# Gated linear attention in chunks of 128 steps instead of 64, inside a one-core encoder layer

**Trace summary.** The page is one execution under the profiler, slowest core; times in us unless marked ns, Lnnn a source line. Parts: engine busy times, 40 slices in busy tenths (PEclk is TensorE's granted clock), DMA queues, the critical chain, the costliest instruction groups (busy, mean ns, idle before and its releaser), DMA issues. The chain is left out here.

```text
span 3519.2 us, 62930 instructions
## 1 busy us (share of the span) xinstructions
PE 3420.7 (97%) x25376; PEld 3377.4 (96%) x25376; DVE 2794.7 (79%) x3531; ACT 1188.0 (34%) x1155; POOL 1971.0 (56%) x1166
## 2 busy tenths in 40 slices
PE   8999999998999999999999999999999999999996
PEld 8999999898999999999999999999999999999986
DVE  5876959624999777777777777777899899999987
ACT  3333332414222234444444444444222222232224
POOL 5453533445344577877877740000778777887741
PEclk9999999999999999999999999999999999999998
DMA  4222222653235678889989887777999999999982
GB/s 158 82 84 68 94 75 82 244 209 123 94 97 168 203 206 229 218 226 229 222 228 228 220 225 228 222 228 257 386 391 378 386 388 398 393 395 400 384 320 106
DMA packets 467695, 815.69 MB, mean 232 GB/s; under 512 B 76176, under 2 KB 373680, under 8 KB 399728
## 3 DMA queue, kind: packets, MB, share of 16 engines
q1 hardware_dynamic: 338016, 543.90, 46.8%
q0 software_dynamic: 85184, 201.75, 17.1%
q10 hardware_dynamic: 44368, 68.47, 5.3%
HBM read 740.91 MB, written 207.22 MB: 269 GB/s over the span
## 5 line engine op out<-in xcount | busy, mean ns | idle before, releaser
L640 POOL TENSOR_TENSOR wl<-wraw,wh 128x512 fp32r<-128x512 f32 x352 | 561.4, 1626 | 635.8 <-ACT wh L1169 627.9
L691 POOL DMA_INDIRECT g_scratch<-picks,g_col x384 | 629.5, 1639 | 186.0 <-issue 146.2
L1169 ACT ACTIVATE wh<-wraw 128x2048 fp32r<-128x2048 f32 x216 | 413.8, 1916 | 838.0 <-DMA wraw<-in_v_t 511.0
L1096 PE MATMUL ps<-Wh,wh 128*128 128x352 f32 x2032 | 659.0, 326 | 24.4 <-DVEq L2064 21.2
L1097 PE MATMUL ps<-Wl,wh 128*128 128x352 f32 x2032 | 656.1, 325 | 0.0
L1040 PE MATMUL ps<-xh,wl 128*128 128x272 f32 x1792 | 518.5, 289 | 0.0
L1040 PE MATMUL ps<-xl,wh 128*128 128x272 f32 x1792 | 515.5, 288 | 0.0
L1040 PE MATMUL ps<-xh,wh 128*128 128x272 f32 x1792 | 515.1, 287 | 0.3 <-DVE wl L1973 0.3
L732 PE MATMUL ps<-xh,wh 128*128 128x272 f32 x2304 | 488.3, 293 | 7.4 <-POOL xl L663 6.3
L677 POOL DMA_INDIRECT s_h<-h_scratch,s_hid x128 | 243.6, 1903 | 427.4 <-DMA h_scratch<-hb 388.7
L732 PE MATMUL ps<-xl,wh 128*128 128x272 f32 x2304 | 479.1, 289 | 0.0
(11 more groups left out here) (322 smaller groups left out, 6986.7 us busy)
## 6 DMA issues: line engine op xcount, KB each, us to landing
wraw<-in_u_t SPq DMA_DIRECT2D x128, 1024.0 KB
v_rows<-in_v_t SPq DMA_DIRECT2D x256, 512.0 KB
wraw<-in_v_t SPq DMA_DIRECT2D x128, 1024.0 KB
wraw<-in_w_in SPq DMA_DIRECT2D x40, 1024.0 KB
g_scratch<-zeros ACTq DMA_DIRECT2D x32, 704.0 KB, 6.5
h_scratch<-hb ACTq DMA_DIRECT2D x64, 352.0 KB
gt<-g_scratch SPq DMA_DIRECT2D x64, 352.0 KB
hg<-h_scratch SPq DMA_DIRECT2D x64, 352.0 KB
```

Of the source, the lines that this page charges most:

```text
L640: ins = nc.gpsimd.tensor_tensor(wl[:, u, part], wraw[:, u, part], f(wh[:, u, part]), ALU.subtract)
L691: nc.gpsimd.indirect_dma_start(g_elem, bass.IndirectOffsetOnAxis(ap=idx, axis=0), gate, None, compute_op=ALU.add).then_inc(g_put, 16)
L1096: mat(out, wh[:, u, d * EG + e], Wh[v][:, e], start=(begin and e == 0), stop=False)
L1169: go(wh[:, u], wraw[:, u], ACT.Copy).then_inc(whi, 1)
```

**Timings so far.**

- median of 3 runs: 3522.81 us (3520.78 to 3527.19)
- span of the profiled execution: 3519.2 us
- TensorE busy: 3420.7 us (97%)
- VectorE busy: 2794.7 us (79%)
- ScalarE busy: 1188.0 us (34%)
- GpSimd busy: 1971.0 us (56%)
- 180 to 330 us, about one head: TensorE / VectorE busy: 148.61 / 117.39 us of 150

**Task.**

```python
def gla_scan(q, k, v, log_a, s0):            # 4 heads, dk = 128, dv = 256
    ...
    def step(S, inp):
        qb, kb, vb, ab = inp
        bcum = jnp.cumsum(ab, axis=2)
        diff = bcum[:, :, :, None, :] - bcum[:, :, None, :, :]
        decay = jnp.exp(jnp.where(causal[:, :, None], diff, -jnp.inf))
        scores = jnp.einsum('bhtk,bhsk,bhtsk->bhts', qb, kb, decay)
        o = (jnp.einsum('bhts,bhsv->bhtv', scores, vb)
             + jnp.einsum('bhtk,bhkv->bhtv', qb * jnp.exp(bcum), S))
        b_last = bcum[:, :, -1:, :]
        S_new = (jnp.exp(b_last[:, :, 0, :])[..., None] * S
                 + jnp.einsum('bhsk,bhsv->bhkv', kb * jnp.exp(b_last - bcum), vb))
        return S_new, o
    S, o = lax.scan(step, s0, (qc, kc, vc, ac))
```

**Modification.** The chunk becomes 128 steps, so there are four chunks and the sample's 32 steps, instead of eight and those. A level of 64 is put ahead of the others, so there are seven levels and the diagonal; the two widest leave the sample out. The buffers with even and odd names change places. Masks, values, decayed keys and scores take 128 partitions. The sample's transposes and its key-value product go with those of the chunks (into bank 6 and, for the keys, bank 7), where before they came after the first were read. The last piece of the head's own projections comes before the diagonal round, and the first convolution piece between that round and the value transposes. Taps are moved along by two.

```diff
-CH = 64
+CH = 128
 NC = TP // CH
-LEVELS = (32, 16, 8, 4, 2, 1)
+LEVELS = (64, 32, 16, 8, 4, 2, 1)
+NL = len(LEVELS)
+WIDE = sum(2 * m > TS for m in LEVELS)
...
-                for l in range(7):
+                for l in range(NL + 1):
                     b = 4 + 2 * (l % 2)
...
                     for c, t0, n in chunks:
-                        if c == NC and l == 0:
+                        if c == NC and l < WIDE:
                             continue
...
                     ins.then_inc(sc_mm, 1)
-                    vg_pieces(h, l + 1)
-
+                    if l < NL:
+                        vg_pieces(h, l + 1)
+
+                conv_piece(h, 0)
                 pe.wait_ge(z_out, 6 * h + 4)
-                pe.wait_ge(sc_out, 7 * h + 7)
-                for c in range(NC):
+                pe.wait_ge(sc_out, (NL + 1) * (h + 1))
+                for c, t0, n in chunks:
                     for v in range(2):
                         col = (c % 2) * DV + v * P
-                        ins = nc.tensor.transpose(ps[0:CH, 4 + c // 2, col:col + P],
-                                                  z[:, 2 + v, c * CH:(c + 1) * CH], ident[:])
-                ins.then_inc(vt_mm, 1)
-                conv_piece(h, 0)
-                pe.wait_ge(vt_out, 2 * h + 1)
-                for v in range(2):
-                    ins = nc.tensor.transpose(ps[0:TS, 4, v * P:v * P + P], z[:, 2 + v, TP:T], ident[:])
+                        ins = nc.tensor.transpose(ps[0:n, 4 + c // 2, col:col + P],
+                                                  z[:, 2 + v, t0:t0 + n], ident[:])
                 ins.then_inc(vt_mm, 1)
                 conv_piece(h, 1)
...
                 pe.wait_ge(kt_out, h + 1)
-                for c in range(NC):
-                    ins = mat(ps[:, 4 + c // 2, (c % 2) * DV:(c % 2 + 1) * DV], kdN[:, c], vN[:, c],
+                for c, t0, n in chunks:
+                    ins = mat(ps[:, 4 + c // 2, (c % 2) * DV:(c % 2 + 1) * DV], kdN[0:n, c], vN[0:n, c],
                               start=True, stop=True)
                 ins.then_inc(p_mm, 1)
                 conv_piece(h, 3)
-                pe.wait_ge(p_first, h + 1)
-                mat(ps[:, 4, 0:DV], kdN[0:TS, NC], vN[0:TS, NC], start=True, stop=True).then_inc(p_mm, 1)
                 conv_piece(h, 4)
...
-                for l in range(6):
-                    if l < 5:
+                for l in range(NL):
+                    if l + 1 < NL:
                         distances(l + 1)
...
-                conv_taps(c1, 18 - lag, 20 - lag)
-                take_scores(4)
                 conv_taps(c1, 20 - lag, 22 - lag)
-                take_scores(5)
-                v_.wait_ge(decay_s, 8 * h + 7)
+                take_scores(NL - 2)
+                conv_taps(c1, 22 - lag, 24 - lag)
+                take_scores(NL - 1)
+                v_.wait_ge(decay_s, (NL + 2) * h + NL + 1)
                 C.done(tt_(qe[1][:], q, qe[0][:], ALU.mult), qb_s)
-                conv_taps(c1, 22 - lag, 24 - lag)
-                take_scores(6)
-                v_.wait_ge(decay_s, 8 * h + 8)
+                conv_taps(c1, 24 - lag, 26 - lag)
+                take_scores(NL)
+                v_.wait_ge(decay_s, (NL + 2) * (h + 1))
                 C.done(tt_(ke[0][:], k, dist[0][:], ALU.mult), kd_s)
-                conv_taps(c1, 24 - lag, CW)
+                conv_taps(c1, 26 - lag, CW)
```

More of the change, by code:

```diff
@@ L200, in program @@
         ke = [at(f"ke{u}", [P, T], F32, M1 + (14 + u) * ROW) for u in range(2)]
[L201 to L205, removed]
+        masks = at("masks", [CH, NL + 1, CH], F32, S0)
+        gw = at("gw", [P, HEADS, P], F32, S0 + 4096)
+        flr = at("flr", [P, T], F32, S0 + 6144)
+        vN = at("vN", [CH, NC + 1, DV], F32, S0 + 8320)
+        scT = at("scT", [CH, NC + 1, CH], F32, S0 + 13440)
         dist1 = at("dist1", [P, T], F32, S0 + 17536)
@@ L321, in program @@
         gs_in, st_out = sem("gla_state_in"), sem("gla_state_out")
-        p_first = sem("first_state_moved")
         cst_in, cst_out = sem("conv_state_in"), sem("conv_state_out")
@@ L856, in gla @@
                 vg_pieces(h, 0)
-                for l in range(7):
+                for l in range(NL + 1):
                     b = 4 + 2 * (l % 2)
-                    a, m = (ke[l % 2], qe[l % 2]) if l < 6 else (z[:, 1], z[:, 0])
-                    if l < 6:
-                        pe.wait_ge(qke, 6 * h + l + 1)
+                    a, m = (ke[(l + 1) % 2], qe[(l + 1) % 2]) if l < NL else (z[:, 1], z[:, 0])
+                    if l < NL:
+                        pe.wait_ge(qke, NL * h + l + 1)
                     if l == 0:
@@ L867, in gla @@
                     if l >= 2:
-                        pe.wait_ge(sc_out, 7 * h + l - 1)
+                        pe.wait_ge(sc_out, (NL + 1) * h + l - 1)
                     for c, t0, n in chunks:
-                        if c == NC and l == 0:
+                        if c == NC and l < WIDE:
                             continue
@@ L893, in gla @@
                 pe.wait_ge(kd_s, h + 1)
-                pe.wait_ge(vt_out, 2 * h + 2)
+                pe.wait_ge(vt_out, h + 1)
                 for c, t0, n in chunks:
-                    ins = nc.tensor.transpose(ps[0:n, 4 + c // 4, (c % 4) * P:(c % 4) * P + P],
-                                              ke[0][:, t0:t0 + n], ident[:])
+                    to = ps[0:n, 7, c * P:(c + 1) * P] if c < NC else ps[0:n, 6, DV:DV + P]
+                    ins = nc.tensor.transpose(to, ke[0][:, t0:t0 + n], ident[:])
                 ins.then_inc(kt_mm, 1)
@@ L906, in gla @@
                 conv_piece(h, 3)
-                pe.wait_ge(p_first, h + 1)
-                mat(ps[:, 4, 0:DV], kdN[0:TS, NC], vN[0:TS, NC], start=True, stop=True).then_inc(p_mm, 1)
                 conv_piece(h, 4)
                 pe.wait_ge(qb_s, h + 1)
-                pe.wait_ge(p_out, 2 * h + 2)
+                pe.wait_ge(p_out, h + 1)
                 def o_ps(v, c, t0, n):
@@ L1241, in decay @@
             def decay(h, l):
-                a.wait_ge(dist_s, 7 * h + l + 1)
-                n = TP if l == 0 else T
-                go(dist[l % 2][:, 0:n], dist[l % 2][:, 0:n], ACT.Exp, scale=1.0 / TAU).then_inc(decay_s, 1)
+                a.wait_ge(dist_s, (NL + 1) * h + l + 1)
+                u, n = (l + 1) % 2, TP if l < WIDE else T
+                go(dist[u][:, 0:n], dist[u][:, 0:n], ACT.Exp, scale=1.0 / TAU).then_inc(decay_s, 1)
             def gla(h):
@@ L1267, in gla @@
                 decay(h, 5)
-                a.wait_ge(sc_mm, 7 * h + 5)
+                decay(h, 6)
+                a.wait_ge(sc_mm, (NL + 1) * h + NL - 1)
                 go(qe[0][:], bcum[:], ACT.Exp, scale=1.0 / TAU).then_inc(decay_s, 1)
@@ L1274, in gla @@
                     conv_value(CT - 1)
-                a.wait_ge(dist_s, 7 * h + 7)
+                a.wait_ge(dist_s, (NL + 1) * (h + 1))
                 go(dist[0][:], dist[0][:], ACT.Exp, scale=1.0 / TAU).then_inc(decay_s, 1)
@@ L1280, in gla @@
                     conv_gate(CT - 1)
[L1281 to L1284, removed]
+                a.wait_ge(vt_mm, h + 1)
+                go(vN[:, 0:NC].rearrange("p (b c) v -> p b (c v)", c=2), ps[:, 4:6, :], ACT.Copy)
+                go(vN[0:TS, NC], ps[0:TS, 6, 0:DV], ACT.Copy).then_inc(vt_out, 1)
                 a.wait_ge(kt_mm, h + 1)
-                go(kdN[:, 0:NC].rearrange("p (b c) v -> p b (c v)", c=4), ps[0:CH, 4:6, :], ACT.Copy)
-                go(kdN[0:TS, NC], ps[0:TS, 6, 0:P], ACT.Copy).then_inc(kt_out, 1)
+                go(kdN[:, 0:NC].rearrange("p c v -> p (c v)"), ps[:, 7, :], ACT.Copy)
+                go(kdN[0:TS, NC], ps[0:TS, 6, DV:DV + P], ACT.Copy).then_inc(kt_out, 1)
                 if nxt:
@@ L1291, in gla @@
                     evict(h, 4)
-                a.wait_ge(p_out, 2 * h + 2)
+                a.wait_ge(p_out, h + 1)
                 a.dma_start(gla_p[:, h], state[:, NC]).then_inc(st_out, 16)
@@ L1587, in blocks @@
                 m = LEVELS[l]
-                n = (TP if m == CH // 2 else T) // (2 * m)
+                n = (TP if l < WIDE else T) // (2 * m)
                 return ap[:, 0:n * 2 * m].rearrange("p (n two m) -> p n two m", two=2, m=m), n, m
@@ L1606, in distances @@
                     b, n, m = blocks(bcum, l)
-                    d, _, _ = blocks(dist[l % 2], l)
+                    d, _, _ = blocks(dist[(l + 1) % 2], l)
                     mid = b[:, :, 0, m - 1:m].to_broadcast([P, n, m])
@@ L1612, in take_scores @@
                 def take_scores(l):
-                    v_.wait_ge(sc_mm, 7 * h + l + 1)
+                    v_.wait_ge(sc_mm, (NL + 1) * h + l + 1)
                     b = 4 + 2 * (l % 2)
@@ L1620, in take_scores @@
                         return
-                    tt_(stmp[:, 0:NC], src, m8, ALU.mult)
-                    dst = scT if l == 1 else stmp
```

(24 more changed lines are left out.)

**Forecast.** TensorE was taken to pace the attention heads: about 29 us less work there, some 7 a head, with most of the last head's 7 turned into waiting, leaves about 22 us. Predicted 3501 us, range 3492 to 3514.

**After the run.** The edit saved 0.62% of the run time.

The changed kernel takes 3504.71 us (median of 4 runs, 3503.64 to 3505.96) against 3523.59 us (3520.78 to 3527.19): a ratio of 0.9938, 95% interval 0.9924 to 0.9951 (the two medians alone divide to 0.9946). The profiled executions span 3504.0 and 3519.2 us.

A forecast was written before the change was run, and what follows sets the result against it.

The forecast's parts named there:

- A wider product costs little more than a narrow one: TensorE's output products in the heads: wider ones also take 120 to 125 ns, so halving their number saves 15.9 us.
- The forecast sum: TensorE over four heads: all savings on its products together, about 29 us, some 7 a head.
- One more score level costs TensorE nothing: Score products on TensorE: 384 at 72 ns are 27.5 us, seven levels of 224 at 123 ns are 27.6; no gain.
- VectorE's added level fits into its idle time: VectorE in each head: about 3 us net more work, mostly fitting in 4.5 us of waiting for the state products.
- A wait of a microsecond at the value transposes: TensorE after the diagonal scores: with no projection piece next, value transposes may wait a microsecond or so for VectorE.
- in the last head ... I expect most of TensorE's 7 us to turn into waiting: Last head, where VectorE has another channel tile's taps: most of TensorE's 7 us saving becomes waiting.

**Why the prediction was right, and where it was wrong.**

The prediction said 3501 us, within 3492 to 3514, about 22 us less than before; measured were 3504.7, 18.9 us less. Its account of the first three heads held in the main; that of the last head missed a loss of 8.3 us.

- **Main cause of the outcome.** While the attention heads run, TensorE sets the pace, and with chunks of 128 it has half the transposes, key-value products, scores-times-values products and (nearly) state products to do. The first two heads each became 7.4 us shorter (150.8 to 143.4), the third 8.9. With those products issued twice in the changed kernel, the heads were back at 151.3 us and the run at 3531.4, so the gain was this time and not fewer hand-overs.
- **A wider product costs little more than a narrow one: right in the main.** The prediction took the output products at 120 to 125 ns whether the chunk has 64 or 128 steps, since both load 128 columns of weights. Scores times values went from 128 instructions in 16.0 us to 64 in 8.4, 131 ns each. Busy time divided by count gives the states times queries 148 ns, 7.1 us instead of the 5.9 forecast, with the ends of short groups in it. The forecast sum, 29 us in four heads or about 7.3 in each, was what the undisturbed heads gave (7.4). The groups' busy sums fell by less, 24.2 us: 24.8 for the four groups, 1.7 for the key transposes, and 2.3 lost on the score levels (29.8 us, where 27.6 were forecast). The weight loads of before fit the equal cost (TensorE's loads, 0 to 640 us: busy us, mean ns | idle us before):

```profile
L873 PEld LDWEIGHTS ps<-qe,ke 128*64 128x64 f32 x384 | 24.2, 138 | 8.0 <-DVE ke L1651 4.8 <-issue 0.6
L923 PEld LDWEIGHTS ps<-qe,state 128*128 128x128 f32 x128 | 14.9, 191 | 0.2
L918 PEld LDWEIGHTS ps<-scT,vN 64*128 64x128 f32 x128 | 14.9, 188 | 1.2 <-issue 0.6
```

  64 rows of 128 columns load as slowly as 128 rows do (188 and 191 ns), and 64 columns of 128 rows faster (138 ns). The Trainium skill's page "TensorE: Matmul & The Clock Gate", in its section "LDWEIGHTS (loading the stationary operand)", has the rule that the columns of a weight load decide its time and its rows do not; by that rule, the trace agrees.
- **One more score level costs TensorE nothing: right in the heads' time.** A full round of a level with its piece of projection took 7.47 us before and 7.30 after. In the second head, from the first score product to the value transposes, it was 53.6 us before and 56.5 after, of which 3.0 are a piece of projection that before came later.
- **VectorE's added level fits into its idle time: right in three heads.** Forecast were about 3 us net a head; measured were 2.2 (2794.7 to 2803.6 us in the run). The prediction took VectorE's 18.2 us of waiting for the state products as 4.5 in each head. They were three waits, in the first three heads, and the last head had none (VectorE's waits before: total, times, longest us):

```profile
DVE state L1678 <- PE ps L903: 18.2, 3, 6.1
```

  In the first three heads they shrank to 0.1 us. A wait of a microsecond at the value transposes did not come.
- **The step that failed: "in the last head ... I expect most of TensorE's 7 us to turn into waiting".** The waiting came, but the head also became 8.3 us longer (127.95 to 136.23), for which the forecast had nothing. The prediction named VectorE's work there and did not follow the moved pieces through that head. The piece of projection that the change puts between the diagonal scores and the value transposes waits there for VectorE's gated values, and the 6 us piece that used to fill that time stands ahead of the diagonal. TensorE stood 11.0 us instead of 1.1 (some 2.9 of them because five of VectorE's taps ran beside GpSimd there and took 6.62 us, and not the 3.73 of another run), then worked at a lower clock (0.53 of full over 6 us), and its late key-value products made VectorE wait 5.8 us. VectorE's busy time in that head stayed at 113 us and its idle time grew by 8.0. With the gated values moved ahead of the keys and taps, and no work taken away, the head took 128.1 us and the run 3497.1; with the old order in that head alone, 126.6 and 3497.8. The same move of the piece alone, in the kernel of 64 steps, lengthened its last head by 10.8 us, of which some 1.5 are a lower clock later in the head. So the 8 us are the order, not the added level's work.
- **What was right about the last head.** In both runs with the order mended the head came out about as long as before the change, and TensorE waited 7.0 to 7.2 us at its end for VectorE's last taps and sums, where it had waited 2.4. That is the forecast waiting: VectorE sets the end of this head. No run took work off VectorE there, so what the head would gain by that stays open.
- **Why 22 us was still near.** The forecast counted about 22 us from three heads and nothing from the last; the profile shows 23.7 us gained in three heads and 8.3 lost in the last. Some 1.5 of the 23.7 are a lower clock in the one profiled execution of before. The medians lie 3.7 us further apart than the two profiled executions, since the profile after was of its longest run and that of before of one of its shorter ones. That the total came within 3.1 us of the forecast, with 8.3 us missed, is in part luck.

**What to carry to other kernels.**

Where an engine sets the pace, count its instructions by what each really costs: here a product with half-filled rows or half the moving columns took nearly the time of a full one (125 and 131 ns for scores times values), so a larger tile halved that time even though it brought another round of scores. When rounds are added to a schedule in which pieces of other work fill the gaps, follow each piece to its own wait in every iteration, the last one above all: a filler that is free in three heads can be the one that waits in the fourth. And read an average wait by iteration: 4.5 us a head were 6 in three heads and none in the last, where the other engine set the end.

**What the runs showed of the hardware.**

**VectorE's taps slow down beside GpSimd.** Five taps took 6.62 us in the changed kernel and 3.73 with the old order in the last head. GpSimd's timeline, of the changed kernel and then of the other:

```profile
558.25 6.43 POOL L641 TENSOR_TENSOR wl<-wraw,wh 128x512 fp32r<-128x512 f32 x4 [7.46 <-ACT wh L1165]
```

```profile
559.31 6.07 POOL L641 TENSOR_TENSOR wl<-wraw,wh 128x512 fp32r<-128x512 f32 x4 [8.76 <-ACT wh L1170]
```

In the first the weight split runs from 558.25 to 564.7 us and the taps from 560.13 to 566.7, beside each other; in the second the taps ran from 555.84 to 559.6, nearly done when the split began. A tap costs 0.75 us alone and 1.3 on the average of those five. With the gated values formed first, the five taps again ran beside the split and took 6.67 us. The Trainium skill's page "SBUF — State Buffer", section "Who interferes with whom", says that a VectorE instruction with two inputs in SBUF contends with a GpSimd instruction that reads SBUF; the trace agrees. So moving work in time can change its length.

**The clock fell with TensorE idle, and also with it busy.** After its 11.0 us wait, in the changed kernel, TensorE's granted clock was 0.53 of 2.4 GHz over the next 6 us (0.5 is the level of 1.2 GHz), and a projection piece that takes 3.1 us at the full clock took 5.6. But it also fell in heads without a wait. Windows of the kernel before (us, then busy us and count of each engine, granted clock, DMA share, GB/s), and of the kernel before with the piece moved:

```profile
475.00:483.00 8.00, 8.00 (x64) 7.52 (x63) 1.61 (x1) 0.28 (x1) 4.37 (x4) 1.00 0.43 147
483.00:487.00 4.00, 4.00 (x28) 3.96 (x28) 0.00 (x0) 0.00 (x0) 0.00 (x0) 0.78 0.11 45
487.00:490.00 3.00, 3.00 (x21) 3.00 (x19) 0.00 (x0) 0.00 (x0) 0.00 (x0) 0.72 0.00 0
```

```profile
174.00:182.00 8.00, 8.00 (x65) 7.59 (x64) 1.61 (x1) 0.66 (x1) 4.79 (x4) 1.00 0.39 127
182.00:186.00 4.00, 4.00 (x25) 3.89 (x25) 0.00 (x0) 0.00 (x0) 0.00 (x0) 0.72 0.29 115
186.00:190.00 4.00, 4.00 (x20) 4.00 (x19) 0.00 (x0) 0.00 (x0) 0.00 (x0) 0.50 0.00 0
```

TensorE was busy without a gap, in the output products of 64 columns and the pieces around them. It cost 1.5 us in the third head of the one, and some 3.1 us in each of the first two heads of the other. None of the profiles with chunks of 128 shows a head lengthened so, but what makes the clock fall there was not tried. The Trainium skill's page "TensorE: Matmul & The Clock Gate", section "What's actually happening", ties the lower clock to TensorE being idle; for the fall behind the 11.0 us wait the trace agrees, and for these two stretches the measurement decides.
